# Attention by pairs of heads: two sets of queries, keys and values, the next pair's projections inside the units, and the last mix after the next pair's first scores

**Trace summary.** One profiled execution on the slowest core, in us unless ns is written; L12 is line 12 of the kernel. 1 busy time (PEld: TensorE's weight loads), 2 busy tenths in 40 slices (PEclk: granted clock), 3 DMA queues, 4 the chain that ended last, 5 costly groups with the idle time before them and its releaser, 6 DMA issues.

```text
span 2190.8 us, 30697 instructions
## 1 busy us (share of the span) xinstructions
PE 2136.2 (98%) x12532; PEld 1778.8 (81%) x12532; DVE 1260.8 (58%) x1925; ACT 505.2 (23%) x814; POOL 901.6 (41%) x492
## 2 busy tenths in 40 slices
PE   6999999999999999999999999999999999999998
PEld 4888888766788888888888888888777787888886
DVE  7998981566664446364565424594267756353453
ACT  3115021354401220110201102312255312010010
POOL 2441442200144344443444443445411356766662
PEclk9999999999999999999999999999999999999999
DMA  7363354233363422222223254536310552322221
GB/s 279 102 139 101 119 198 130 86 115 118 134 220 113 187 103 96 68 72 93 78 87 101 72 221 169 129 126 222 118 49 21 190 180 84 115 96 96 96 97 67
DMA packets 105391, 267.81 MB, mean 122 GB/s; under 512 B 22650, under 2 KB 42490, under 8 KB 103470
## 3 DMA queue, kind: packets, MB, share of 16 engines
q1 hardware_dynamic: 68928, 190.87, 25.5%
q10 hardware_dynamic: 36334, 75.07, 10.5%
HBM read 227.56 MB, written 37.88 MB: 121 GB/s over the span
## 4 chain that ended last, share of the span: by engine, by line
PE 87%; DVE 9%; DMA 1%; ACT 1%; issue 1%; SPq 0%; POOL 0%; DVEq 0%; POOLq 0%; ACTq 0%
PE ps L472 66%; PE ps L1055 3%; PE ps L1069 2%; PE ps L926 2%; PE ps L1106 2%; PE ps L481 2%; PE ps L590 2%; DVE t_out L2222 2%; DVE t_in L2222 1%; PE ps L785 1%; PE ps L967 1%; PE ps L1002 1%; PE ps L487 1%; PE ps L955 1%; PE ps L915 1%
## 5 line engine op out<-in xcount | busy, mean ns | idle before, releaser
L1298 POOL TENSOR_SCALAR whi<-raw 128x1024 fp32r<-128x1024 f32 x244 | 272.6, 1117 | 1237.4 <-PE ps L472 671.6
L1301 POOL TENSOR_TENSOR wlo<-raw,whi 128x1024 fp32r<-128x1024 f32 x244 | 629.5, 2580 | 20.4
L472 PE MATMUL ps<-hh,whi 128*128 128x512 f32 (+1 forms) x1560 | 465.7, 355 | 0.3 <-DVE ada L616 0.3
L472 PE MATMUL ps<-hh,wlo 128*128 128x512 f32 (+1 forms) x1560 | 462.4, 353 | 0.0
L472 PE MATMUL ps<-hl,whi 128*128 128x512 f32 (+1 forms) x1560 | 461.7, 352 | 0.0
L472 PEld LDWEIGHTS ps<-hh,whi 128*128 128x128 f32 x1560 | 254.7, 188 | 43.7 <-ACT mr L1736 1.0
L472 PEld LDWEIGHTS ps<-hl,whi 128*128 128x128 f32 x1560 | 254.6, 188 | 43.0 <-issue 0.2
L472 PEld LDWEIGHTS ps<-hh,wlo 128*128 128x128 f32 x1560 | 254.1, 188 | 42.3
L2155 DVE SCALAR_TENSOR_TENSOR x<-ps,ada,x 128x512 f32<-128x512 f32 x120 | 75.5, 659 | 341.5 <-PE ps L472 341.4
L472 PE MATMUL ps<-midh,whi 128*128 128x512 f32 (+1 forms) x768 | 233.7, 358 | 1.8 <-DVE midl L2185 1.8
L472 PE MATMUL ps<-midh,wlo 128*128 128x512 f32 (+1 forms) x768 | 231.1, 355 | 0.0
(11 more groups left out here) (259 smaller groups left out, 2972.2 us busy)
## 6 DMA issues: line engine op xcount, KB each, us to landing
raw<-in_w_main SPq DMA_DIRECT2D x244, 512.0 KB, 3.3
ada_gap<-in_ada_w SPq DMA_DIRECT2D x40, 512.0 KB, 10.5
ada_mixer<-in_ada_w SPq DMA_DIRECT2D x32, 512.0 KB, 4.0
g_d<-gt ACTq DMA_DIRECT2D x24, 384.0 KB, 2.4
gl<-g_d ACTq DMA_DIRECT2D x8, 1152.0 KB, 7.0
ada_first<-in_ada_w SPq DMA_DIRECT2D x16, 512.0 KB, 15.3
cout_d<-cz SPq DMA_DIRECT2D x12, 512.0 KB, 5.0
cout<-cout_d ACTq DMA_DIRECT2D x6, 1024.0 KB, 9.0
```

The lines of the kernel that those rows point to most:

```text
L472: ins = pe.matmul(ps[:, p % 4, a:b], ww[:, w % W_SLOTS, kw * P:(kw + 1) * P], xx[:, kx, a:b], start=(first and i == 0 and j == 0), stop=(l ...
L1298: pool.tensor_scalar(whi[:, u, :], raw[:, u % 2, :], 1.0, 0.0, ALU.mult, ALU.add).then_inc(w_split.sem, 1)
L1301: pool.tensor_tensor(wlo[:, u, :], raw[:, u % 2, :], whi[:, u, :].bitcast(F32), ALU.subtract).then_inc(w_split.sem, 1)
```

**Timings so far.**

| | before |
|---|---|
| median of 3 runs | 2196.62 us |
| profiled execution, its time / span | 2192.62 us / 2190.8 us |
| mean granted TensorE clock | 0.993 |
| TensorE busy | 2136.2 us (98%) |
| VectorE busy | 1260.8 us (58%) |
| ScalarE busy | 505.2 us (23%) |
| chain that ended last, by engine | PE 87%, DVE 9%, DMA 1%, ACT 1% |

**Computes.**

```python
DEPTH, D_MODEL, SEQ, CTX_LEN, N_HEADS = 2, 1024, 512, 256, 8
def hybrid_layer(x, xc, ...):                  # called for l = 0 (context updated) and l = 1 (not)
    ...
    qn, qr = mla_q(za, q_norm, w_uq)           # queries of 8 heads, 64 + 32 channels, rank 384
    qr = apply_rope(qr, cos, sin)
    kn, v, kr = mla_kv(za, kv_norm, w_ukv)     # keys and values, rank 256; kr is shared by the heads
    kr = apply_rope(kr, cos, sin)
    o_attn = latent_attention(qn, qr, [ckn, kn], [ckr, kr], [cv, v])   # 512 queries, 768 keys
    ...                                        # Fourier and state-space branches
    if update_ctx:                             # only l = 0
        co_attn = attend(cqn, cqr, ckn, ckr, cv)                       # 256 queries, 256 keys
def attend(q_nope, q_rope, k_nope, k_rope, v):
    s = q_nope @ k_nope + q_rope @ k_rope
    return softmax(s * ATTN_SCALE) @ v
```

**Change tried.** The head pairs take turns in two sets of buffers for queries, keys and values (`h2 % 2`). The rotated shared keys, rows 64 to 96, are moved into the second set by four DMAs of ScalarE's queue. PSUM is addressed as one row of 4096 columns (`flat`). In layer 0 the next pair's keys are projected in unit 8, the latent columns of its queries in units 9 and 11, its values in unit 1 of its own and the context columns of its queries in unit 3 of its own. In layer 1 the queries are projected in units 2 and 4, the keys and four blocks of the values in unit 6, and the last two blocks in unit 1 of the pair itself. The last mix of a pair comes after the next pair's first scores: in layer 0 behind its third scores, in layer 1 in three parts, one in each of its units 0 to 2. The copies and subtractions of the branch inputs `osm` move from pairs 1 and 2 to pair 3.

```diff
-VALUES_PAIR = (2, 3)
+VALUES_AT = (2048, 3072)
+TURNED_AT, KEYS_AT, QUERIES_AT, SPARE_AT = 2048, 0, ((2048, 1024), (3584, 3584)), (3072, 3584)
+def scores_at(l, u):
+    return 512 if l == 0 and u == 10 else 1024 * (u % 2)
...
-        kkh = rest("kkh", 15360, [P, 2, TOK], F32R)
-        kkl = (rest("kkl0", 86016, [P, TOK], F32R), at("kkl1", HREG + 27648, [P, TOK], F32R))
-        qqh = rest("qqh", 49152, [P, 2, TOK], F32R)
-        qql = [at(f"qql{j}", HREG + 30720 + 3072 * j, [P, TOK], F32R) for j in range(2)]
-        qqt = [at(f"qqt{j}", HREG + 30720 + 3072 * j, [P, TOK]) for j in range(2)]
-        vv = rest("vv", 55296, [P, TOK // P, P])
+        kkh = (at("kkh0", HREG, [P, 2, TOK], F32R), rest("kkh1", 15360, [P, 2, TOK], F32R))
+        kkl_pair = at("kkl0", HREG + 6144, [P, 2, TOK], F32R)
+        kkl = ([kkl_pair[:, j] for j in range(2)],
+               [rest("kkl10", 86016, [P, TOK], F32R)[:, :], at("kkl11", HREG + 27648, [P, TOK], F32R)[:, :]])
+        qqh = (at("qqh0", HREG + 12288, [P, 2, TOK], F32R), rest("qqh1", 49152, [P, 2, TOK], F32R))
+        qql = [at(f"qql{r}", HREG + (18432, 30720)[r], [P, 2, TOK], F32R) for r in range(2)]
+        qqt = [at(f"qqt{r}", HREG + (18432, 30720)[r], [P, 2, TOK]) for r in range(2)]
+        vv = (at("vv0", HREG + 24576, [P, TOK // P, P]), rest("vv1", 55296, [P, TOK // P, P]))
...
+            def scores(h2, u):
+                j, b = units[u]
+                r = h2 % 2
+                if u == 0 and h2:
+                    pe.wait_ge(k_lo.sem, k_lo.at((l, h2, 1)))
+                    pe.wait_ge(q_lo.sem, q_lo.at((l, h2, "main0")))
+                elif u < 2:
+                    pe.wait_ge(k_lo.sem, k_lo.at((l, h2, j)))
+                    pe.wait_ge(q_lo.sem, q_lo.at((l, h2, f"main{j}")))
+                if u >= 2:
+                    pe.wait_ge(exp_ready.sem, exp_ready.at((l, h2, u - 2)))
+                elif h2:
+                    pe.wait_ge(exp_ready.sem, exp_ready.at((l, h2 - 1, len(units) - 2 + u)))
+                s0 = scores_at(l, u)
+                qh, ql = (v[0:96, j, b * P:b * P + P] for v in (qqh[r], qql[r]))
...
+            pe.wait_ge(g_ready.sem, g_ready.at((l, N_GATES - 1)))
+            if l:
+                pe.wait_ge(k_lo.sem, k_lo.at((l, 0, 1)))
+            project_v(0, VALUES_AT[l], range(TOK // P), "last")
+            pe.wait_ge(kr_moved.sem, kr_moved.at((l, 2)))
+            pe.wait_ge(k_lo.sem, k_lo.at((l, 0, 1)))
+            scores(0, 0)
+            scores(0, 1)
             for h2 in range(4):
...
+                modulation = ADA_FIRST + h2
                 for u, (j, b) in enumerate(units):
                     if u + 2 < len(units):
...
+                        scores(h2, u + 2)
+                    if l == 0 and h2 and u == 0:
+                        mix(h2 - 1, 2, 2)
+                    if l and h2 and u < 3:
+                        mix(h2 - 1, 1, u)
                     if u >= 5 and (u - 5) % 4 < 3:
...
+                        mix(h2, (u - 5) // 4, (u - 5) % 4)
+                    if l == 0 and h2 and u == 1:
+                        pe.wait_ge(ol_ready.sem, ol_ready.at((l, h2 - 1)))
+                        project_v(h2, SPARE_AT[0], range(TOK // P), "last")
+                    if l == 0 and h2 and u == 3:
+                        pe.wait_ge(v_act.sem, v_act.at((l, h2, "last")))
+                        project_q(h2, 0, SPARE_AT[0] - LAT, [(LAT, TOK)], None)
+                        project_q(h2, 1, SPARE_AT[0] - LAT + CTX, [(LAT, TOK)], "tile")
+                    if l and h2 and u == 1:
+                        pe.wait_ge(v_act.sem, v_act.at((l, h2, "first")))
+                        project_v(h2, SPARE_AT[1], range(4, TOK // P), "last")
+                    if h2 < 3 and l == 0:
+                        if u == 8:
+                            project_k(h2 + 1, KEYS_AT)
+                        if u == 9:
+                            project_q(h2 + 1, 0, QUERIES_AT[0][0], [(0, LAT)], "main0")
+                        if u == 11:
+                            pe.wait_ge(exp_ready.sem, exp_ready.at((l, h2, 10)))
+                            project_q(h2 + 1, 1, QUERIES_AT[0][1], [(0, LAT)], "main1")
+                    elif h2 < 3:
+                        if u == 2:
+                            pe.wait_ge(v_act.sem, v_act.at((l, h2, "last")))
+                            wait_w(pe, t0 + pair_tile(h2 + 1))
+                            project_q(h2 + 1, 0, QUERIES_AT[1][0], [(0, LAT)], "main0")
+                        if u == 4:
+                            pe.wait_ge(q_lo.sem, q_lo.at((l, h2 + 1, "main0")))
+                            project_q(h2 + 1, 1, QUERIES_AT[1][1], [(0, LAT)], "main1")
+                        if u == 6:
+                            pe.wait_ge(exp_ready.sem, exp_ready.at((l, h2, 6)))
+                            project_k(h2 + 1, KEYS_AT)
+                            pe.wait_ge(q_lo.sem, q_lo.at((l, h2 + 1, "main1")))
+                            project_v(h2 + 1, SPARE_AT[1], range(4), "first")
                     pe.wait_ge(p_ready.sem, p_ready.at((l, h2, u)))
...
+                    if u:
                         pe.wait_ge(pt_evac.sem, pt_evac.at((l, h2, u - 1)))
+                    elif h2:
+                        pe.wait_ge(pt_evac.sem, pt_evac.at((l, h2 - 1, len(units) - 1)))
+                    else:
+                        pe.wait_ge(v_act.sem, v_act.at((l, 0, "last")))
                     kb = range(6) if b < 4 else range(4, 6)
...
+                    slot = (len(units) * h2 + u) % 3
                     for c in kb:
...
+                        ins = pe.transpose(flat[:, TURNED_AT + c * P:TURNED_AT + c * P + P], pr[:, slot, c * P:c * P + P],
+                                           ident[:, :])
                     ins.then_inc(pt_done.sem, pt_done.mark((l, h2, u)))
...
+                    if l == 0 and 3 <= u < 10 and u % 2:
+                        if u == 3:
+                            pe.wait_ge(v_act.sem, v_act.at((l, h2, "last")))
+                        for s in (u - 3, u - 2):
+                            pe_ada(pe, 8 * modulation + s)
                 if h2 < 3:
...
+                    scores(h2 + 1, 0)
+                    if l == 0:
+                        pe_turn(pe, modulation)
+                    scores(h2 + 1, 1)
+            branch(0)
+            if l == 0:
+                pe_turn(pe, ADA_FIRST + 3)
+            for third in range(3):
+                if third == 2 or groups == 2:
+                    mix(3, groups - 1, third)
...
+            def move_shared_keys():
+                act.wait_ge(w_used.sem, w_used.at(l * N_TILES + gate_tile(N_GATES - 1)))
+                act.wait_ge(kr_split.sem, kr_split.at((l, 2)))
+                act.dma_start(kkh[0][64:96, :, :].bitcast(F32), kkh[1][64:96, :, :].bitcast(F32)).then_inc(kr_moved.sem, kr_moved.mark((l, 0), 16))
+                for j in range(2):
+                    act.dma_start(kkl[0][j][64:96, :].bitcast(F32), kkl[1][0][64:96, :].bitcast(F32)).then_inc(
+                        kr_moved.sem, kr_moved.mark((l, "low", j), 16))
+                act.dma_start(kkl[1][1][64:96, :].bitcast(F32), kkl[1][0][64:96, :].bitcast(F32)).then_inc(
+                    kr_moved.sem, kr_moved.mark((l, 2), 16))
...
+            load_values(1)
+            copy_values(0, VALUES_AT[l], 0, 6, "last")
+            exponent(0, 0)
             for h2 in range(4):
...
+                if 0 < h2 < 3:
+                    act.wait_ge(v_done.sem, v_done.at((l, h2 - 1, "last")))
+                    load_values(h2 + 1)
                 for u, (j, b) in enumerate(units):
                     if u + 1 < len(units):
...
+                        exponent(h2, u + 1)
+                    if l == 0 and h2 and u == 2:
+                        copy_values(h2, SPARE_AT[0], 0, 6, "last")
+                    if l == 0 and h2 and u == 4:
+                        copy_ends(h2, SPARE_AT[0])
+                    if l and h2 and u == 2:
+                        copy_mixed(h2 - 1)
+                    if l and h2 < 3 and u in (3, 5):
+                        copy_query(h2 + 1, u // 4, QUERIES_AT[1][u // 4], LAT)
+                    if l and h2 < 3 and u == 7:
+                        copy_keys(h2 + 1, 1, KEYS_AT)
+                    if h2 == 3 and 1 <= u < 7:
+                        i = u - 1
+                        hi, src = ((osh, osm), (ofh, of))[i // 3]
+                        if i == 0:
+                            act.wait_ge(sc_done.sem, sc_done.at((l, 3, 0)))
+                        if i == 3:
                             act.wait_ge(fr_moved.sem, fr_moved.at(l))
...
+                        if i == 5:
+                            act.wait_ge(pv_done.sem, pv_done.at((l, 2, groups - 1)))
+                        act.copy(hi[:, i % 3, 0:n], src[:, i % 3, 0:n]).then_inc(os_hi.sem, os_hi.mark((l, i)))
...
+                    if l == 0 and h2 < 3:
+                        if u in (8, 9):
```

(163 more changed lines are left out.)

203 lines of the change are left out of this document (79 added, 124 removed).

**After the run.** Change in run time: +1.3%.

The change makes the kernel slower: 2225.76 us median of 5 runs (2218.72 to 2227.21) against 2196.62 us of 5 runs of the kernel before. The ratio is 1.0131, with a 95% interval of 1.0114 to 1.0148.

What follows compares the result with a forecast made beforehand. TensorE was taken to bound both attention stretches, its idle time being what can be won. About +2.5 us at three layer 1 boundaries (7.5) less 1.2 us in layer 0 gave 6 us more: 2202 us, range 2188 to 2212.

Steps and rivals of the forecast that it cites:

- the new waits of TensorE in layer 1: Layer 1: TensorE would newly wait for the first exponential, the key copies and normalised probabilities: about 1.2, 2 and twice 1 us.
- filled units: Both layers: units given more TensorE work would save 1 to 2 us a pair in layer 1, 1.5 us in layer 0.
- the rotation ahead of the normalisation: Layer 1, units 2 and 4: rotation precedes the next normalisation in VectorE's order, costing about 1 us each time.
- the key copies: Layer 1 boundaries: key copies stand behind ScalarE's copy of transposed probabilities, costing another 2 us.
- The sum: Whole kernel: 7.5 us lost in layer 1 less 1.2 us won in layer 0, or 6 us more.
- the credit: Layer 1: 1 to 2 us a pair saved by fuller units, and 0.6 us of earlier boundary waiting gone.
- the bare exponential: Pair start: maximum (0.96) and exponential (0.91) covered by the second scores only, leaving about 1.2 us uncovered.
- the old wait: TensorE's waiting between pairs before the change; 0.6 us of it was to go at each layer 1 boundary.
- The sum for layer 0: Layer 0 boundaries: 0.6 us over the old boundary, plus 0.5, less 1.5: about -0.4 us, three times.
- the new waits of a boundary: Layer 0: second query's late rotation 1.8 us, second exponential behind the last mix's copy 1.3, uncovered start 1.2.
- The strongest way to the other side: Both layers: VectorE and ScalarE run ahead, waits never show; saves about 12 us, 2185 us; faster by over 0.2%: 0.29.

**Why the prediction was wrong.**

It forecast a slowdown of 6 us (2202 us, with 2188 to 2212 as its range); the kernel took 2225.76 us, 29 us more than before. The sign was right, and so were the new waits of TensorE in layer 1, nearly to their size. What failed is that the clock was priced at nothing, and that filled units (more TensorE work in each, so that it would wait less) were credited with time that was not there to be won.

**The main cause.** The change puts the next pair's work into the units, and in four places an engine then has to wait, in its own order, while work that TensorE needs stands behind it or comes after it: VectorE at the rotation ahead of the normalisation and ScalarE at a copy ahead of the key copies in layer 1, ScalarE at the moves of the shared keys ahead of the first key copies, and TensorE at the second query in layer 0, with nothing put there to cover the wait. TensorE's idle time grew by 15.4 us in layer 1 and by 0.9 us in layer 0, and in the two layers 15.3 us more went to the lower clock. With the first three orders altered the kernel took 2205.2 us, and with the last mix of layer 0 also put into the uncovered wait 2194.2 us, as much as the kernel before (ratio 0.9995, 0.9981 to 1.0008), with every other part of the change still in it.

**The clock was left out.** This is the largest step that failed. The sum priced every wait by its own length, though the profile of before already showed the clock at 0.96 and 0.95 in two of the pairs of layer 0 and at 0.89 in the first pair of layer 1. For layer 0 the forecast was 0.4 us saved at each of three boundaries between pairs; the layer grew by 10.3 us, with 0.9 us more of idle time and 11.7 us more lost to the clock. With 20 unused matmuls (9.0 us) put into the waits the clock of this stretch stayed at 1.00 (0.93 with the change), and with the wait for the second query cut from 2.00 to 0.99 us by 1 us of useful work it stayed at 1.00 too.

**The waits of layer 1 were right, the credit was not.** For three boundaries the forecast had 6 us for the rotation ahead of the normalisation, 6 us for the key copies and 3.6 us for the bare exponential, 15.6 us together. The waits for normalised probabilities grew from 1.7 to 8.2 us, those for the keys from 0 to 5.2 us, those for the exponential from 0.3 to 4.2 us: also 15.6 us. Against them the forecast set 1 to 2 us a pair that filled units would save and 0.6 us of the old wait, and so came to 7.5 us; the layer grew by 18.5 us. TensorE had been idle for only 2.4 us in all of this layer before, so there was not that much to save, and 3.6 us came from the clock. Moving the rotation alone gave back 7.8 us, putting the key copies first alone 10.5 us.

**The sum for layer 0 was right by luck.** The forecast took the new waits of a boundary (1.8, 1.3 and 1.2 us) to be 0.6 us more than the old ones. Its own numbers give 4.3 us against 2.2, some 2 us more. Measured were 2.76 us against 2.13 at the first boundary, 0.6 us more after all, and 2.0 and 2.3 us at the other two. The 1.5 us a pair that filled units were to give back does not show here either: with the three orders altered TensorE was idle for 12.9 us in this layer, against 11.0 before.

**Not in the forecast at all:** the four DMAs that ScalarE issues ahead of the first key copies. With them behind the copies TensorE waited 1.3 us less ahead of the first scores of layer 0 and about 2 us less at the start of layer 1; the kernel took 2217.0 us, 8.7 us less than the change. The rest of these 8.7 us was not traced to the order.

**The strongest way to the other side,** that VectorE and ScalarE run far enough ahead for the waits not to show, fell: VectorE was ahead, but idle for 2.14 us in front of an instruction that could not start.

**What stays open.** When a wait is followed by the lower clock was not isolated. The first pair of layer 0 ran at 0.87 in the profiled execution of the change, and at 1.00 in two others with the same instructions up to there and as long a wait ahead of it; it is worth about 3 us in the length of that pair (39.4 and 36.4 us). Before the change, the same waits of 1.56 and 0.57 us between pairs of layer 0 were followed by a low clock at two boundaries and not at the third. And with all orders altered, layer 1 took 2 to 4 us more than before; the waits put that to the exponential without cover (4.8 us against 0.3), which no run removed.

**What to carry to other kernels.**

When work is moved ahead into a pipelined loop, check each engine's own order: put an instruction whose operand comes late behind the work that the bottleneck engine waits for next, and cover what wait is left with work that has to be done anyway. Price a wait of TensorE by its length and by the slower stretch behind it: where a trace shows the granted clock under 1.00 after such waits, moving 1 us of work into one can be worth 3 us or more. Removing one of several waits can bring back more than its length, and the gains of several need not add (27.0 us singly, 20.6 us together), so alter them singly and together before the layout itself is blamed. And before time is credited to a change, look how long the engine was idle in that stage: more than that can't be won from its waits.

**What the runs showed of the hardware.**

- Between pairs of layer 0 a wait of 2.0 us, followed by another of 0 to 0.75 us, put about 7 us of the work there at the lower clock (twice 0.07 of a pair of 48.5 us), or half as much at two boundaries, and did so 15 times in 15; 0.99 us followed by 0.73 us did not in three, at the same place and with 1 us of work moved ahead of the wait.
- No length of a wait separates the two outcomes: 1.56 and 0.57 us were followed by the lower clock at two of three boundaries of the kernel before. A single wait of 1.21 us in layer 1 was followed by it in the kernel with the mix put back (0.87 and 0.79 in two windows of 5 us from 1660 us), while the three orders alone, with the same instructions in that layer, kept 1.00 throughout.
- Matmuls of 128x256 float32 with all 128 output columns, added to keep TensorE at work, took 0.45 us each (6.72 us for 15, two records each). The mix, with the same 256 columns and two heads of 64 output columns by turns, takes 0.27 us a matmul (1.08 us for 4, also two records each).
- Four DMA issues stood ahead of ScalarE's first key copy, and its idle time there was 3.03 us, put down to "issue"; before, without them, it was 1.23 us.
